# GpSimd multiplies half of the gated one-hots in the expert layer

**Profiler page.** The page is one execution under the profiler, slowest core; times in us unless marked ns, Lnnn a source line. Parts: engine busy times, 40 slices in busy tenths (PEclk is TensorE's granted clock), DMA queues, the critical chain, the costliest instruction groups (busy, mean ns, idle before and its releaser), DMA issues.

```text
span 2038.2 us, 33778 instructions
## 1 busy us (share of the span) xinstructions
PE 1990.5 (98%) x13448; PEld 1807.6 (89%) x13448; DVE 1508.5 (74%) x2550; ACT 1085.9 (53%) x1669; POOL 164.5 (8%) x92
## 2 busy tenths in 40 slices
PE   8999999999999999899999999999999999999999
PEld 7998879889888998689988779999999999888888
DVE  6776984777666775877756977899899996555555
ACT  6654832366555665666645665545544445555554
POOL 0000022300010000210001013232000000000000
PEclk9999998999999999899999999999999999999999
DMA  6566421256655666246566335546544446656664
GB/s 209 198 207 205 137 84 53 94 182 201 206 187 182 201 204 191 75 155 205 198 202 216 121 132 189 175 160 205 176 149 152 146 151 202 206 200 203 206 200 162
DMA packets 98172, 353.08 MB, mean 173 GB/s; under 512 B 10976, under 2 KB 12896, under 8 KB 97504
## 3 DMA queue, kind: packets, MB, share of 16 engines
q1 hardware_dynamic: 98016, 350.91, 52.1%
HBM read 349.82 MB, written 1.05 MB: 172 GB/s over the span
## 4 chain that ended last, share of the span: by engine, by line
PE 77%; DVE 15%; ACT 4%; issue 2%; POOL 1%; DMA 0%; SPq 0%; DVEq 0%; ACTq 0%
PE psum L312 16%; PE psum L314 16%; PE psum L313 16%; PE psum L326 15%; PE psum L327 7%; DVE tile_low L219 4%; ACT tile_high L207 1%; PE psum L956 1%; DVE peer_active L3133 1%; PE psum L1035 1%; PE psum L418 1%; DVE peer_onehot L3124 1%; PE psum L2846 1%; PE psum L1155 1%; POOL small L1790 1%
## 5 line engine op out<-in xcount | busy, mean ns | idle before, releaser
L219 DVE TENSOR_TENSOR tile_low<-raw_tiles,tile_high 128x1024 fp32r<-128x1024 f32 x608 | 752.5, 1240 | 346.6 <-ACT tile_high L207 346.1
L207 ACT ACTIVATE tile_high<-raw_tiles 128x1024 fp32r<-128x1024 f32 x642 | 675.0, 1053 | 393.6 <-PE psum L314 389.0
L326 PE MATMUL psum<-hT,tile_high 128*128 128x512 f32 x1408 | 463.5, 383 | 3.4 <-DVE hT L564 1.9
L327 PE MATMUL psum<-hT,tile_low 128*128 128x256 f32 x1408 | 383.8, 273 | 0.0
L312 PE MATMUL psum<-hT,tile_high 128*128 128x256 f32 x1152 | 324.9, 282 | 3.8 <-DVE tile_low L219 3.4
L314 PE MATMUL psum<-hT,tile_low 128*128 128x256 f32 x1152 | 317.6, 276 | 0.0
L313 PE MATMUL psum<-hT,tile_high 128*128 128x256 f32 x1152 | 317.5, 276 | 0.0
L312 PE MATMUL psum<-tile_high,hT 128*128 128x512 f32 (+1 forms) x816 | 312.0, 382 | 4.2 <-DVE tile_low L219 2.5
L313 PE MATMUL psum<-tile_low,hT 128*128 128x512 f32 (+1 forms) x816 | 308.4, 378 | 0.0
L314 PE MATMUL psum<-tile_high,hT 128*128 128x512 f32 (+1 forms) x816 | 308.2, 378 | 0.0
L326 PEld LDWEIGHTS psum<-hT,tile_high 128*128 128x128 f32 x1408 | 266.1, 189 | 41.0 <-DVE hT L564 2.1
(11 more groups left out here) (365 smaller groups left out, 2520.5 us busy)
## 6 DMA issues: line engine op xcount, KB each, us to landing
raw_tiles<-ffn_in_dram SPq DMA_DIRECT2D x176, 512.0 KB, 4.3
raw_tiles<-peer_u_dram SPq DMA_DIRECT2D x128, 512.0 KB, 3.4
raw_tiles<-peer_v_dram SPq DMA_DIRECT2D x128, 512.0 KB, 3.9
raw_tiles<-ffn_out_dram SPq DMA_DIRECT2D x88, 512.0 KB, 4.3
raw_tiles<-w_kv_dram SPq DMA_DIRECT2D x16, 512.0 KB, 4.1
raw_tiles<-in_gates_dram SPq DMA_DIRECT2D x16, 512.0 KB, 3.2
raw_tiles<-peer_q_dram SPq DMA_DIRECT2D x16, 512.0 KB, 4.3
raw_tiles<-w_k_dram SPq DMA_DIRECT2D x8, 512.0 KB, 4.3
```

Source lines behind the costliest of these rows:

```text
L207: scalar.activation(k.high[:, n % SLOTS, :], k.raw[:, n % RAW_SLOTS, :], ACT.Copy).then_inc(*k.tile_high_made.mark(n))
L219: vector.tensor_tensor(k.low[:, n % SLOTS, :], k.raw[:, n % RAW_SLOTS, :], k.high[:, n % SLOTS, :].bitcast(F32), ALU.subtract).then_inc(*k ...
L326: k.tensor.matmul(both_sums, high[:, c, :], both, start=(c == 0), stop=(c == KC - 1), skip_group_check=True)
L327: ins = k.tensor.matmul(both_sums[:, 0], low[:, c, :], both[:, 0], start=False, stop=(c == KC - 1), skip_group_check=True)
```

**Old kernel.**

- time, median of 3: 2038.86 us (2037.39 to 2039.52)
- profiled execution, span: 2038.2 us
- TensorE matmul busy: 1990.5 us (98%)
- VectorE busy: 1508.5 us (74%)
- ScalarE busy: 1085.9 us (53%)
- GpSimd busy: 164.5 us (8%)
- steps with lots: about 1445 to 1671 us of the span

**Task.**

```python
expert = jnp.take_along_axis(cand_i, best_pos, axis=-1)      # i * 128 + j
gate = jax.nn.softmax(best_s, axis=-1)
act = jax.nn.gelu(jnp.einsum('thkd,td->thk', u[expert], xb).astype(jnp.float32), approximate=False)
return jnp.einsum('thk,thkd->td', (gate * act).astype(v.dtype), v[expert])
```

**Change tried.** GpSimd makes the product of gates and one-hots for the second pair of tokens of each lot, and VectorE only that of the first. A new semaphore tells TensorE, and VectorE before it rewrites `j_hot`, that GpSimd is done. Four semaphores for the loads of x become two, one for each half of the columns, so that a wait for one block of tokens now waits for both blocks' loads.

```diff
 def x_ready(k, s, tb, half):
-    return k.x_loaded[tb][half].at("x") if after is None else k.x_updated.at((after, tb, half))
+    return k.x_loaded[half].at("x") if after is None else k.x_updated.at((after, tb, half))
...
 def lot(q):   # TensorE
         tensor.wait_ge(*k.hot_made.at(q))
+        tensor.wait_ge(*k.hot_made_by_pool.at(q))
...
+def gated_pair(engine, r, q, s):
+    shape = [P, PARTS, KEYS, 2]
+    return engine.tensor_tensor(r["j_gates"](q)[:, s], r["j_hot"][:, s].unsqueeze(1).to_broadcast(shape),
+                                r["gates_of"](q)[:, :, 2 * s:2 * s + 2].unsqueeze(2).to_broadcast(shape), ALU.mult)
...
 def hots(q):   # VectorE
         if q >= 2:
             vector.wait_ge(*k.lots_done.at(q - 2))
+        if q:
+            vector.wait_ge(*k.hot_made_by_pool.at(q - 1))
...
-                             ALU.is_equal).then_inc(*k.hot_steps.mark())
+                             ALU.is_equal).then_inc(*k.hot_steps.mark(q))
...
-        shape = [P, PARTS, KEYS, 2]
-        for s in range(pairs):
-            ins = vector.tensor_tensor(j_gates[:, s], j_hot[:, s].unsqueeze(1).to_broadcast(shape),
-                                       r["gates_of"](q)[:, :, 2 * s:2 * s + 2].unsqueeze(2).to_broadcast(shape), ALU.mult)
-        ins.then_inc(*k.hot_made.mark(q))
+        gated_pair(k.vector, r, q, 0).then_inc(*k.hot_made.mark(q))
...
 def pool_peer(k):
+    pool, r = k.pool, k.room["peer"]
     pool_x(k, "peer")
     split_low_on_pool(k, N_TILES)
+    for q in range(LOTS):
+        pool.wait_ge(*k.hot_steps.at(q))
+        gated_pair(pool, r, q, 1).then_inc(*k.hot_made_by_pool.mark(q))
```

More of the change, by code:

```diff
@@ L3110, in hots @@
     def hots(q):
-        i_hot, j_hot, j_gates = r["i_hot"](q), r["j_hot"], r["j_gates"](q)
+        i_hot, j_hot = r["i_hot"](q), r["j_hot"]
         vector.wait_ge(*(k.hot_made.at(q - 1) if q else k.picked_made.at(1)))
@@ L3256, in vector_program @@
     k.vector.wait_ge(*k.loaded["cols"].at("cols"))
-    for tb in range(TB):
-        for half in range(2):
-            k.vector.wait_ge(*k.x_loaded[tb][half].at("x"))
+    for half in range(2):
+        k.vector.wait_ge(*k.x_loaded[half].at("x"))
     place_h(k, MOVING)
@@ L3298, in sync_program @@
             sync.dma_start(k.x[:, tb, half_of(half)], k.A["x"][tb][:, half_of(half)]).then_inc(
-                *k.x_loaded[tb][half].mark("x", by=16))
+                *k.x_loaded[half].mark("x", by=16))
         if half == 0:
@@ L3383, in program @@
     k.landed = [signal(f"landed_{i}") for i in range(RAW_SLOTS)]
-    k.x_loaded = [[signal(f"x_loaded_{tb}_{half}") for half in range(2)] for tb in range(TB)]
+    k.x_loaded = [signal(f"x_loaded_{half}") for half in range(2)]
     k.loaded = {name: signal(f"loaded_{name}") for name in LOADS}
@@ L3511, in program @@
     k.hot_made = signal("hot_made")
+    k.hot_made_by_pool = signal("hot_made_by_pool")
     k.lots_done = signal("lots_done")
```

**Outcome.** New time over old: 1.0183, so slower.

The changed kernel takes 2076.17 us (2075.44 to 2076.61), where the kernel before takes 2038.86: the ratio is 1.0183, with a 95% interval of 1.017 to 1.0195. It is slower by 37.3 us. The prediction was 2037 us, and the time lies above its range.

What follows compares the result with a forecast made beforehand. The prediction took TensorE to bound the stretch that the change touches, with VectorE close behind. Only the late loss of about 2 us was to go, the merged load signal adding nothing: 2038.9 - 2 = 2037 us, range 2034 to 2043.

Steps and rivals of the forecast that it cites:

- it was to fall by 32.6: In the 64 steps with lots, one of two gated multiplications leaves VectorE: 0.51 us a step, 32.6 us in all.
- The merged load signals at the start: At the kernel's start, the merged signal waits for transfers issued ahead of the identity matrix anyway: costs nothing.
- TensorE sets the pace of these steps before: In the 64 steps, TensorE is the limit, busy 75.00 of 75.00 us in the first two thirds; 3.53 us a step.
- VectorE's load is mostly hidden behind it: In the 64 steps, all of the 32.6 us beyond about 2 us was hidden behind TensorE and buys nothing.
- GpSimd has the room: In each step, GpSimd's multiplication takes an estimated 1.9 us, with 3.1 us of room before the one-hots are rewritten.
- about 2 us of TensorE's waiting were to be had: In the late steps, TensorE's loss to VectorE should go: about 2 us off the end.
- VectorE then has slack to the end of the stretch: With one gated multiplication gone from each of the 64 steps, VectorE has slack throughout, so TensorE's late loss should go.
- The way to a slower end that the prediction named: GpSimd's multiplication stretches to 3.5 us, VectorE waits, steps take 4.0 us: about 2070 us; slower by over 0.2%: chance 0.23.

**Why the prediction was wrong.**

**The main cause.** While GpSimd's product runs, VectorE's product of the same step is held: it takes 1825 ns instead of 549. VectorE's bill for the gated products rises by 116.8 - 65.1 = 51.7 us, where it was to fall by 32.6. VectorE had idled for 226 - (69.02 + 71.48 + 73.64) = 11.9 us in the 226 us of these steps before; the remaining 39.8 us lie on the path, near the 37.3 us measured. The first and last matmuls of the lots lie 222.6 us apart before (1447.5 to 1670.1) and 259.9 after (1447.3 to 1707.2): 3.53 and 4.13 us a step, and the difference, 37.3 us, is the whole loss. These are the two stretches, before and after (length; busy us of TensorE's matmuls, its weight loads, VectorE, ScalarE, GpSimd; granted TensorE clock, DMA share, GB/s):

```profile
1447.50:1670.10 222.60, 220.81 (x2282) 217.91 (x2282) 211.05 (x409) 98.59 (x187) 0.00 (x0) 1.00 0.45 151
1447.30:1707.20 259.90, 227.85 (x2283) 217.82 (x2281) 259.90 (x346) 97.60 (x187) 100.03 (x63) 1.00 0.40 129
```

VectorE, which fills the whole stretch after the change, sets its length. TensorE's growing wait for the one-hots (1.8 to 31.9 us) is 30.1 us of the loss; the other 7.0 stand in its busy time, for the same matmuls. It looks as if fewer of them overlap around each wait.

The merged load signals at the start add nothing, as the prediction had it: the first matmul of the lots begins at 1447.3 us after and 1447.5 before. The reason given, that the transfers were issued ahead of the identity matrix, holds in the code for the first half of the columns alone; the second half is issued behind it.

**That it is the hold and not something else** was shown by three runs. With VectorE doing both products as before, and GpSimd beside it multiplying tensors that no one else uses, the kernel took 2105.27 us in its one run, and the product that met GpSimd 1826 ns: the data need not be shared. With GpSimd's product replaced by a write of zeros to the same elements (so that the second pair's gates are left out), with all signals and waits in place, it took 2035.32 us, and VectorE's product 0.55: the signals don't cost it, nor the output tensor. With GpSimd started after VectorE's product it took 2090.45 us, and the low part, which is fp32, was held instead: it isn't the bf16 product alone.

The Trainium skill has this on its page "SBUF — State Buffer", section "Who interferes with whom": VectorE with two SBUF inputs contends with a GpSimd instruction that reads SBUF, not with one that only writes it. Its section "Summary: rules for kernel authors" adds that the second one to issue fully blocks until the first finishes. The runs agree: 1825 against 549 ns beside a GpSimd multiplication, 552 beside a memset, and in the run with the later start both orders occur, a held low part of 2.38 us and a held GpSimd product of 2.39. They set a two-input product against a memset; that GpSimd's reading makes the difference is the Trainium skill's account, which no run here tests by itself.

**Step by step.** That TensorE sets the pace of these steps before, and that VectorE's load is mostly hidden behind it, was right. That GpSimd has the room was right too: its product was put at 1.9 us, takes 1.59, and is over long before the next step's one-hots. That about 2 us of TensorE's waiting were to be had was about right in size: the run in which GpSimd only writes gained 3.3, with an interval of 1 to 5.

The step that failed is "VectorE then has slack to the end of the stretch". It took VectorE's remaining instructions at their durations from a stretch in which GpSimd did nothing (x0 in all its windows), and so put what GpSimd's work costs VectorE at nothing; it was 1.28 us a step (1825 - 549 ns), more than the 0.51 us saved. The way to a slower end that the prediction named had a like price (2070 us) but the victim was the wrong one: GpSimd was to be stretched to 3.5 us by VectorE and to keep VectorE waiting. GpSimd ran at nearly its own speed (1.59 us, where it took 1.47 when it started undisturbed behind VectorE's product), and VectorE was stretched.

**The trace of the kernel before showed it.** 100 us ahead of these steps GpSimd makes low parts too, while VectorE makes low parts as well, and sums of two SBUF inputs. Three lines of VectorE's timeline and one of GpSimd's there:

```profile
1344.97 2.42 DVE L219 TENSOR_TENSOR tile_low<-raw_tiles,tile_high 128x1024 fp32r<-128x1024 f32 x1
1347.31 3.58 DVE L3055 TENSOR_TENSOR peer_active<-peer_active 128x256 f32<-128x256 f32 x4
...
1401.49 1.42 DVE L3055 TENSOR_TENSOR peer_active<-peer_active 128x256 f32<-128x256 f32 x4
...
1343.95 5.66 POOL L231 TENSOR_TENSOR tile_low<-raw_tiles,tile_high 128x1024 fp32r<-128x1024 f32 x2 [2.32 <-ACT tile_high L207]
```

Beside GpSimd's two low parts (1343.95 to 1349.61) VectorE's low part takes 2.42 us instead of 1.22, and four sums take 3.58 us, where the same four at 1401.49, with GpSimd idle, take 1.42. A held instruction shows no idle time and no releaser; it only gets longer. So the means by line (the low part's 1221 ns in these steps, 1240 over the whole span) all but hide it, and the lines of the waits don't have it at all. The shortest, median and longest durations (in ns) of one instruction do. Here are the sums, and a maximum search that reads one tensor, in 1330 to 1410 us of the kernel before:

```profile
L3055 DVE TENSOR_TENSOR peer_active<-peer_active x16: 409/411/2570, 1335.6 to 1402.5; 128x256 f32<-128x256 f32 x16
L3024 DVE MAX8 peer_active<-peer_active x16: 408/409/430, 1337.1 to 1403.9; 128x8 f32<-128x256 f32 x16
```

The longest sum takes 2570 ns instead of 411. No search takes more than 430, though some run beside GpSimd's low parts (the last starts at 1403.9; GpSimd works from 1403.47 to 1408.18).

**What to carry to other kernels.**

Before work moves from VectorE to GpSimd, look in the trace for a stretch where both already run at once and compare the longest with the shortest duration of one VectorE instruction there; a mean over a quiet stretch is not its price. Price the move by what the GpSimd instruction holds up: here 0.51 us of relief a step bought 1.28 us of hold, because what VectorE runs next has two SBUF inputs as well. What VectorE runs beside GpSimd should read at most one operand from SBUF, or GpSimd's part should only write: a maximum search of one input and a weighing with one operand in PSUM kept their durations beside GpSimd, and a product kept its own beside a memset.

**What the runs showed of the hardware that was not expected.**

The hold works both ways and goes by who starts first: with GpSimd 0.18 us ahead, VectorE's fp32 low part took 2.38 us instead of 1.2; with the low part 0.16 us ahead, GpSimd's product took 2.39 us instead of 1.47. A GpSimd memset of the same 768 elements (0.74 us) left VectorE's product at 0.55 us. VectorE's weighing, with one operand in PSUM and one in SBUF, took 0.37 us at width 216 with GpSimd's product under way, as with GpSimd idle.
